# Moving three weight splits of VectorE and ScalarE at the ends of the mixture of experts and of the mixers

## The edit

Three pieces of work change their places; none is added or removed.

- Layer 0's MoE: VectorE writes the low part of the first chunk of `ov` ahead of `v_moe_out`, and no longer after `v_diag`.
- ScalarE writes the high parts of both chunks of `ov` ahead of its four squares of `x`, and no longer one after the second square and one after the fourth.
- In both layers of the second block VectorE writes the low part of `wo` (0, 1) after the mixers, and no longer ahead of the last part of `v_mix`.

```diff
--- before.py
+++ after.py
@@ -1881,8 +1881,7 @@
             if r in (4, 8, 12, 14):
                 for u in self.tiles_of(r - 1):
                     self.v_y(v, l, u)
-        if l:
-            self.v_split(v, "z", 0, 0, 0, ahead=0)
+        self.v_split(v, *(("z", 0, 0, 0) if l else ("ov", 0)), ahead=0)
         self.v_moe_out(v, l)
 
     def v_moe_out(self, v, l):
@@ -2310,8 +2309,6 @@
                     v.wait_ge(*v.last)
                     v.tt(g2, g2, V.sg[:, v.before, q, 512 * h:512 * h + 512], ALU.add).then_inc(*v.up("dve"))
                     v.mark("mixed", l, h, q)
-                    if (h, q) == (1, 1):
-                        self.v_split(v, "wo", l, 0, 1, ahead=0)
                     if h == 1:
                         self.v_mix(v, l, q)
                 yield
@@ -3288,10 +3285,8 @@
         self.a_split(a, "eo", 1, 0)
         xs = lambda *name: (lambda h, t: a.at("x", *name, h, t))
         self.a_moe(a, 0, "a1", "eo", EXTRA[0])
-        self.a_stats(a, "b0", self.x, xs("moe", 0), self.s1, 0, halves=(0,))
-        self.a_split(a, "ov", 0, ahead=0)
-        self.a_stats(a, "b0", self.x, xs("moe", 0), self.s1, 0, halves=(1,))
-        self.a_split(a, "ov", 1, ahead=0)
+        self.a_split(a, "ov", 0, ahead=1)
+        self.a_stats(a, "b0", self.x, xs("moe", 0), self.s1, 0)
         for p in (6, 7):
             self.a_mod(a, 1, p)
         self.a_norm(a, "b0", self.cadj[:, 3, :], self.shift(1, 0), self.hT, H, [("scale", 1, 0)],
@@ -3361,7 +3356,6 @@
         self.v_moe(v, 0, "a1", "eo", EXTRA[0])
         self.v_cond_scale(v, 1, 0, self.K("n1a", 8, 8))
         self.v_diag(v, "b0", self.s1, 0)
-        self.v_split(v, "ov", 0, ahead=0)
         self.v_norm(v, "b0", self.cadj[:, 3, :], self.shift(1, 0), self.hT, H, [], [("hT used", "a1")])
         self.v_odd(v)
         self.v_moe(v, 1, "b1", "oo", EXTRA[1])
@@ -3370,7 +3364,7 @@
                         [("hT used", ("d", 0)) if l else ("hT used", "b1")])
             self.v_z(v, l)
             self.v_mixers(v, l)
-            for h, i in ((1, 0), (1, 1)):
+            for h, i in ((0, 1), (1, 0), (1, 1)):
                 self.v_split(v, "wo", l, h, i, ahead=0)
             self.v_out(v, ("wo", l), None)
             self.v_norm(v, ("d", l), self.K("n2b", 8 * l, 8), None, self.hT, H, [], [("pT used", l)])
```

## The computation

```python
def first_block(x, ...):
    for i in range(DEPTH):                        # DEPTH = 2
        a = modulate(h_lat, norm1_g[i], sh1, sc1)
        y = even_mixer(a, ...) if i % 2 == 0 else odd_mixer(a, ...)
        h_lat = h_lat + g1 * y
        h_lat = h_lat + g2 * hier_moe(modulate(h_lat, norm2_g[i], sh2, sc2), *moe_args)
    ...
def odd_mixer(h, w_in, ...):
    u, v, hx, bg, cg = jnp.split(h @ w_in, ...)   # v's columns of w_in: "ov" in the kernel
    v = rms_norm(v...)
    ...
def second_block(x, ...):
    for l in range(DEPTH):
        h = rmsnorm(x, norm1_g[l])
        ...
        mixed = jnp.sum(gates * lifted, axis=2)
        x = x + mixed @ w_out[l]                  # "wo" in the kernel
        h2 = rmsnorm(x, norm2_g[l])
        x = x + jnp.square(jax.nn.relu(h2 @ w_up[l])) @ w_down[l]
```

## Baseline

| | before |
|---|---|
| median of 3 runs | 1678.03 us (1675.07 to 1678.43) |
| profiled execution, its own time | 1678.43 us |
| its span in the profile | 1676.7 us |
| TensorE busy, share of the span | 1550.4 us, 92% |
| VectorE busy | 821.7 us, 49% |
| ScalarE busy | 739.6 us, 44% |
| GpSimd busy | 595.2 us, 35% |
| chain that ended last | TensorE 75%, VectorE 17%, ScalarE 4%, DMA 2% |

### Profiler output for the unedited kernel

How to read it: one execution, slowest core, us unless ns; L and a number is a source line. 1 busy time by engine, 2 the same in 40 slices (tenths; PEclk the granted TensorE clock), 3 DMA queues, 4 the chain that set the end, 5 groups by cost and what they waited for, 6 DMA issues and landing times.

```text
span 1676.7 us, 23289 instructions
## 1 busy us (share of the span) xinstructions
PE 1550.4 (92%) x9590; PEld 1253.5 (75%) x9590; DVE 821.7 (49%) x1470; ACT 739.6 (44%) x1057; POOL 595.2 (35%) x227
## 2 busy tenths in 40 slices
PE   5999989999997999989889899999998798899997
PEld 4867867875996778578666658999886676589996
DVE  2734578324866764163664463522437733645222
ACT  3334366423436654143445344444434454354442
POOL 1200034320000442135555225655546443246543
PEclk9999889999997999999999999999999899999999
DMA  9597279769625786753343354555443333355550
GB/s 386 196 327 277 87 269 343 267 234 388 264 83 201 254 322 226 279 195 132 106 136 122 103 192 156 196 179 181 169 148 114 116 105 134 132 187 196 192 185 25
DMA packets 51225, 327.22 MB, mean 195 GB/s; under 512 B 5936, under 2 KB 5936, under 8 KB 17456
## 3 DMA queue, kind: packets, MB, share of 16 engines
q1 hardware_dynamic: 51120, 325.73, 53.8%
HBM read 324.66 MB, written 1.05 MB: 194 GB/s over the span
## 4 chain that ended last, share of the span: by engine, by line
PE 75%; DVE 17%; ACT 4%; DMA 2%; issue 1%; POOL 1%; DVEq 0%; SPq 0%; ACTq 0%
PE ps L224 19%; PE ps L225 18%; PE ps L226 18%; PE ps L221 16%; DVE lo L232 4%; DMA raw<-in_wmod 2%; DVE pb L2755 1%; PE ps L2704 1%; ACT hi L229 1%; DVE z L232 1%; DVE s L240 1%; ACT pb L229 1%; POOL lo L232 1%; DVE pb L232 1%; DVE rt L232 1%
## 5 line engine op out<-in xcount | busy, mean ns | idle before, releaser
L232 POOL TENSOR_TENSOR lo<-raw,hi 128x2048 fp32r<-128x2048 f32 (+2 forms) x76 | 354.2, 4670 | 647.4 <-ACT hi L229 647.4
L229 ACT ACTIVATE hi<-raw 128x2048 fp32r<-128x2048 f32 (+2 forms) x192 | 350.5, 1858 | 43.5 <-POOL big L232 16.9
L232 DVE TENSOR_TENSOR lo<-raw,hi 128x2048 fp32r<-128x2048 f32 (+1 forms) x116 | 291.8, 2531 | 97.1 <-ACT hi L229 96.9
L232 POOL TENSOR_TENSOR loh<-rawh,hih 128x1024 fp32r<-128x1024 f32 x64 | 156.0, 2450 | 141.9 <-ACT hih L229 141.6
L224 PE MATMUL ps<-hTh,hi 128*128 128x256 f32 x640 | 182.6, 285 | 5.4 <-DVE hTl L232 2.9
L225 PE MATMUL ps<-hTl,hi 128*128 128x256 f32 x640 | 181.8, 284 | 0.0
L226 PE MATMUL ps<-hTh,lo 128*128 128x256 f32 x640 | 181.7, 284 | 0.0
L224 PEld LDWEIGHTS ps<-hTh,hi 128*128 128x128 f32 x640 | 123.4, 193 | 7.2 <-issue 3.5
L224 PE MATMUL ps<-hi,hTh 128*128 128x512 f32 (+3 forms) x320 | 118.9, 372 | 10.2 <-DVE hTl L232 5.6
L225 PEld LDWEIGHTS ps<-hTl,hi 128*128 128x128 f32 x640 | 123.5, 193 | 0.5
L226 PEld LDWEIGHTS ps<-hTh,lo 128*128 128x128 f32 x640 | 123.5, 193 | 0.0
(11 more groups left out here) (306 smaller groups left out, 2990.1 us busy)
## 6 DMA issues: line engine op xcount, KB each, us to landing
raw<-in_wgu SPq DMA_DIRECT2D x64, 1024.0 KB, 4.9
raw<-in_wmod SPq DMA_DIRECT2D x48, 1024.0 KB, 6.9
raw<-in_wdn SPq DMA_DIRECT2D x32, 1024.0 KB, 5.6
rawh<-in_wgt SPq DMA_DIRECT2D x64, 512.0 KB, 3.8
raw<-in_wup SPq DMA_DIRECT2D x32, 1024.0 KB, 4.8
raw<-in_wdown SPq DMA_DIRECT2D x32, 1024.0 KB, 5.1
raw<-in_wz SPq DMA_DIRECT2D x12, 1024.0 KB, 4.7
raw<-in_wbr SPq DMA_DIRECT2D x8, 1024.0 KB, 4.9
```

Source lines behind the costliest of these rows:

```text
L229: return self.e.activation(o, a, f, **kw)
L232: return self.e.tensor_tensor(o, a, b, op)
```

## Timing with the edit

New time over old: 1.0099, so slower.

The changed kernel took 1695.89 us (median of 4 runs, 1695.36 to 1696.67) against 1678.23 us before (4 runs), a ratio of 1.0099 with a 95% interval of 1.0085 to 1.0113. It is slower by 17.7 us, more than was forecast (1689.0 us, range 1684.5 to 1693.0). The profiled execution of the changed kernel happened to be its quickest (1689.58 us, span 1687.8), so its trace shows some 6 us less of the loss than the median; the second trace of the same kernel (span 1693.9) is set beside it where that matters.

The account below looks back on a forecast made before the run. The prediction took TensorE to bound the kernel, waiting on VectorE at the three places. It summed 3.6 us at the MoE's end, 5.4 at wo and 2 for a slower start to 11, giving 1689.0 us, range 1684.5 to 1693.0.

Parts of the forecast that it names:

- The sums behind the landing: End of layer 0's MoE: VectorE's sums for x wait for ov's chunk, landing 10.5 us after issue, and end 4.7 us later.
- its chain: End of the MoE: from the sums for x over the squares and the diagonal to the norm; 3.6 us lost in net.
- The 1.1 us given back: Behind the diagonal: ov's low part no longer stands there, regaining about 1.1 us that stood beyond TensorE's first norm products.
- The wait at wo: Each mixer end: TensorE waits for the low part of wo (0, 1), 2.7 us lost, twice, 5.4 in all.
- the slow clock: At the norm: after the longer wait TensorE starts slower, at half the granted clock; 2 us added.
- the 10.1 us of the forecast: The longer waits forecast: 4.7 us at the MoE's end, before the 1.1 us gain, and 5.4 us at the mixer ends.

## Review

### Why the prediction had the direction and the waits, and fell short in the slow products behind them

The forecast was slower by 11 us, to 1689.0 us; measured were 17.7 us, 1695.89 us, outside its range. The main cause of the loss is shown: VectorE now does a weight split ahead of work for which TensorE waits, at three places (the norm ahead of ov's products, and the second chunk of wo in both layers), and TensorE, idle for longer, then runs its next products at half the clock. In the two traces of the changed kernel the three longer waits cost 10.8 and 11.9 us, and the products behind them 3.3 and 4.5 us, together 14.1 and 16.4 us.

- **The sums behind the landing.** The prediction said that the sums for x would wait for a chunk that lands 10.5 us after its issue, and put their delay at 4.7 us. The order of events was as it said; the size was 5.4 and 6.5 us, since the chunk landed 11.1 and 12.2 us after its issue in the two executions, and not 10.5. In the changed kernel with ov's low part put behind the sums, and nothing else altered, the wait ahead of the norm fell from 7.82 to 4.85 us, and the kernel took 1.0046 times the time before instead of 1.0099 or 1.0102. The remaining part at that place is ScalarE's: its squares of x now stand behind two high parts of 1.9 us each, which wait for their landings. The prediction had not named that, but its chain was the longer of the two and covered it.
- **The 1.1 us given back.** The low part that no longer stands behind the diagonal was to give 1.1 us back. It gave nothing in the changed kernel, where the norm's products were slow (5.69 and 6.73 us for its 32 instructions instead of 3.84): VectorE, freed, waited 2.17 us for the first of them, where it had been busy before. With TensorE kept busy through the wait 0.81 us of it appeared.
- **The wait at wo.** TensorE was to wait 2.7 us longer in each layer for the low part of wo (0, 1). It waited 3.77 us instead of 1.07 in both, 2.70 longer. This step was exact, and with this move alone it was the same.
- **The step that failed: the slow clock.** The prediction added 2 us for it, once, at the norm, because a wait of 4.92 us elsewhere was followed by products of 0.79 us. It did not carry that over to the two waits at wo, although 1.07 us and its own 2.7 us more make 3.8. There the granted clock was 0.5, the lower level of 1.2 GHz, in the 3 us behind the wait in each layer, a product took 0.43 us from start to start instead of 0.23, and each layer lost 1.5 us more (1.46 to 1.63); at the norm the products lost what the freed low part should have gained and 0.3 to 1.3 us beyond. That is 3.3 to 4.5 us where the prediction, its 2 us less the 1.1 us gain, had 0.9. That the clock is the reason, and not, say, the low parts themselves, is shown by keeping TensorE busy in the same waits with products of a constant: the gaps at wo stayed 2.71 us longer, the granted clock was 1.0, and the products behind them took their old time to 0.06 us. The median fell from 1693.79 to 1688.44 us on the same chip, though the intervals of the two ratios overlap slightly.
- **What stays open.** Of the 17.7 us the traces place 14.1 and 16.4. Of the 6.7 us by which the forecast fell short, 2.4 and 3.6 are then the slow clock, 0.7 and 1.8 waits longer than the 10.1 us of the forecast, and 3.6 and 1.3 have no place. The moves of ov alone took 4.2 us more than before and that of wo alone 6.3 by their medians, though their traces show 6.1 and 8.6 us at the places. Outside the three places the same instructions took from 4.7 us less to 0.9 us more than before in these traces, and low stretches of the clock lay in different places. The norm at ov, unchanged and behind the same wait of 2.4 us, took 3.84 us in one execution and 5.33 in another. Products of 128 x 256 near 1020 us, behind a wait of 0.97 us, took 0.28 us each in the trace of the kernel before and 0.41 in that with the moves of ov alone, though no move touches them. So the trace of the kernel before, against which the places are counted, is itself one draw of several. That may be all of the rest, but it was not isolated.

The Trainium skill, in "TensorE: Matmul & The Clock Gate", section "HAM oscillation — how this bites in real kernels", shows a kernel in which a long enough wait for data between bursts of products lets the gate fall to half the clock, so that the next burst starts slow, and says that this is paid at every such wait and not once. The traces here agree, with a clock of 0.5 behind each of the waits of 7.82, 3.77 and 3.77 us. The same page of the Trainium skill, section "What's actually happening", says that the gate's observation runs freely and does not start anew with the kernel, so that the point at which the clock changes varies from run to run. The 3.84 and 5.33 us for the same products would fit that, but no run here isolates it.

### What to carry to other kernels

A split or any other preparation may be hoisted only past work that waits anyway, and only if its input is there: read the landing of the chunk (issue plus time to landing, which varied from 10.3 to 12.4 us over the eight traces here) against the start of the work that it would then hold up. Moved behind a step instead, it must not be what the busiest engine wants next. And a longer idle time of TensorE costs its length and then slow products: 2.70 us of waiting became 4.2 to 4.4 us at each of the two places, so the slow start has to be added at each lengthened wait. Where another engine is what the next products wait for, the slow products can cost nothing: with the move of wo alone the unchanged norm took 1.5 us longer, and its place 0.08.

### What the runs showed of the hardware that was not expected

- A wait does not by itself say whether the clock falls: behind waits of 2.39 and 2.40 us the norm's 32 instructions took 3.84 us in one execution, at a granted clock of 1.0, and 5.33 us in another, whose first 3 us were at 0.5. Behind the wait of 3.77 us at wo the clock fell in all eight cases of four traces, with 1.45 to 1.65 us lost each time; behind the wait of 1.07 us that the same place has otherwise, in none of four cases of two traces.
- Products whose result nobody uses held the clock at 1.0 over stretches of 7 and 4 us in which TensorE otherwise waits: they kept it busy for 6.29 us of the first and 2.84 of the second. Each of these fp32 products of 128 x 128 became two instructions (54 from 27).
